# Hybrid decoder trunk on eight cores: a norm weight row spread by TensorE, a first key product placed earlier, splits moved from GpSimd to VectorE, and forget rows read from SBUF

## The chip, the cores and the metric

The kernel runs on the 8 cores of one Trainium2 chip, with the same program and different data on each core, and no traffic between cores. The metric is the device time of the slowest core in microseconds (us).

## The reference, cut to what matters

The input x has 1024 tokens of 1024 channels, float32. One layer is computed, with three sub-layers and residual adds, then a final norm:

```
h = rms_norm(x, mix_norm)                       # per token, over 1024 channels
z = h @ w_in   # a_b, a_c, a_u, q, k, v, f_logit(16), c_val, c_gate, 3 gates
y_a = (a_b * conv3(a_c * a_u)) @ w_out_a
log_f = log_sigmoid(f_logit + b_forget);  c = cumsum(log_f over tokens)
s = q k^T / 8 + c[query] - c[key], causal; softmax; o = p v       # 16 heads of 64
y_b = o @ w_out_b
y_c = silu(layer_norm(conv31(c_val * sigmoid(c_gate)) + bias)) @ w_out_c
x += (ga*y_a + gb*y_b + gc*y_c) @ w_o
x += memory cross-attention(rms_norm(x));  x += swiglu(rms_norm(x))
out = rms_norm(x, final_norm)
```

Core c computes the 128 output tokens of block c. Its x holds the tokens up to that block, padded in front to 1024 tokens; keys and values are computed for all of them, everything else for the last 128 (and the conv halos).

## The kernel before, in words

Arithmetic is float32 by parts: a value is split into a rounded float32r part `hi` (ScalarE, a copy that rounds) and the remainder `lo` (VectorE or GpSimd, a subtraction), and a product is the three matmuls hi*hi, hi*lo, lo*hi (PASSES).

Weights come as tiles of 128x1024 (512 KB), numbered in order of use. SP loads them (`load_tile`) into a ring of 5 raw slots at first; the load of tile n waits until tile n-5 has been split. ScalarE makes `w_hi` (`split_hi`, L295) and, one tile after the other, VectorE or GpSimd makes `w_lo` (`split_lo`, L300); `by_pool(n)` says which tiles are GpSimd's. Six split slots: `w_hi` of tile n waits for the product of tile n-6. `splits.before(m)` in an engine's program means: first do all of this engine's splits up to tile m+5. Tiles 0 to 8 are K, V, forget, Q, c_val, c_gate, a_c, a_u, a_b of the first pair of heads (T_K[0]=0, T_V[0]=1, T_F=2, T_Q[0]=3, T_C[0]=4 and 5, T_A[0]=6 to 8); from tile 9 (T_PAIR) on each further pair has 8 tiles, Q, K, V, c_val, c_gate, a_c, a_u, a_b.

Start. SP loads x in 8 blocks of 128 tokens, tiles 0 to 2 between them. For each block b: ScalarE squares and takes the root (`norm_square`, L399, L401), VectorE takes the reciprocal and scales by it and the norm weight row `prob[:, 0, :]` (`norm_scale`, L405, L410), TensorE transposes 8 times 128x128 into PSUM bank pair 2 + b % 2 (`norm_transpose`, L414), ScalarE copies the hi part into `h_t` (`rounded`, L421) and VectorE the lo part (`remainder`, L424). The norm weight row comes by a DMA on ScalarE's queue that reads the row 128 times; a second DMA there brings `par` (conv weights, biases). TensorE's order is written out by hand: transposes of blocks 0, 1, 2, then the key product over blocks 0 and 1 (`first_keys(0)`, 24 matmuls of 256 columns), transposes of block 3, the value product over blocks 0 and 1, and then, for each block, transposes and a product in turn. `norm_transpose(b)` waits for n_ready(b + 1) and, from block 2, for n_lo(b - 1).

Then the forget product (tile 2, `f_done`), the last keys and values, queries(0), the transposes of v, branch_c(0) and branch_a(0) (tiles 4 to 8), queries(1), and scores(0), which waits for qq, kk, the bias rows in kb and qb (`rows_in`), `ac_ready` and `ab_ready`. branch_a's tile 7 goes to the PSUM bank in which c_val stood and waits for `val_ready`; tile 8 waits for `cg_ready`. Beside it ScalarE and VectorE make the log of the forget gates (L892 to L896, L1145, L1148), the running sum (L1150) and its two parts `c_st` (16 partitions). GpSimd writes c_st to DRAM (`c_rows`) and reads the rows of a pair back into kb and qb with four DMAs. Then come 8 pairs of heads in the same pattern, and after them the gates, the out projections, cross-attention and the FFN.

VectorE's order around the first pair is L1247 to L1264, ScalarE's is L929 to L941, GpSimd's L482 to L513, TensorE's L632 to L658.

## Time and profile before

| | |
|---|---|
| time, median of 2 runs | 647.01 us (646.05 to 647.97) |
| the profiled execution | 645.64 us; its span on the slowest core, 5: 643.8 us |
| spans of cores 0 to 7 | 642.7, 643.0, 641.8, 641.8, 641.3, 643.8, 643.7, 640.0 us |
| TensorE busy | 605.7 us, 94% |
| VectorE busy | 506.1 us, 79% |
| ScalarE busy | 346.3 us, 54% |
| GpSimd busy | 40.4 us, 6% |

The profiled time is 1.84 us above the span of its slowest core. The trace is of all cores; where no core is named, the rows are core 5's. Times in rows are microseconds from the first instruction of the core, unless a column says ns.

### The profile page before, as it was taken

Reading aid. Unit: us, or ns where it says so; the run is one execution under the profiler, and the core shown is the slowest. Engines: PE = TensorE matmul, PEld = TensorE weight load, DVE = VectorE, ACT = ScalarE, POOL = GpSimd, SP = SyncE. Lnnn points to the kernel's source line nnn. Section 1 sums busy time; section 2 is a strip of 40 time slices with the busy share of each in tenths; the row PEclk is TensorE's granted clock in tenths of the full one; section 3 lists DMA queues with packets and bytes.
Section 4 is the critical chain, followed back from the end, with each engine's and each line's share of the span. In section 5 each row is a group of like instructions: output and inputs, shape, how many; then the busy total and the mean of one; then the engine's idle time right before and its main releaser. Section 6 shows DMA issues by size and latency. Waiting matters only on the chain.

```text
span 643.8 us, 8724 instructions; the slowest of 8 cores (640.0 to 643.8 us)
## 1 busy us (share of the span) xinstructions
PE 605.7 (94%) x3374; PEld 523.5 (81%) x3374; DVE 506.1 (79%) x790; ACT 346.3 (54%) x432; POOL 40.4 (6%) x64
## 2 busy tenths in 40 slices
PE   2899899999999999999999999599889999999996
PEld 1899888889889898898888988488668977888884
DVE  2854896986949949689598699799798749988895
ACT  4755642425325343354242555857587648767674
POOL 1341310100101001001010000000000000000000
PEclk9999799999999999999999999988899979888899
DMA  8921531603316125052161479998999978999900
GB/s 243 320 65 70 167 106 66 198 33 107 124 34 198 66 66 165 34 162 69 62 200 36 125 241 290 324 303 286 321 340 283 338 276 235 334 343 315 330 18 34
DMA packets 33562, 117.94 MB, mean 183 GB/s; under 512 B 4640, under 2 KB 4800, under 8 KB 33504
## 3 DMA queue, kind: packets, MB, share of 16 engines
q1 hardware_dynamic: 31104, 112.74, 54.4%
q0 software_dynamic: 2128, 3.96, 2.3%
q10 hardware_dynamic: 288, 0.68, 0.4%
q8 instruction: 27, 0.44, 0.3%
q14 instruction: 15, 0.12, 0.1%
HBM read 116.70 MB, written 0.66 MB: 182 GB/s over the span
## 4 chain that ended last, share of the span: by engine, by line
PE 77%; DVE 13%; DMA 5%; ACT 2%; issue 1%; SPq 0%; DVEq 0%; ACTq 0%
PE ps L322 30%; PE ps L355 21%; PE ps L339 9%; DVE w_lo L300 7%; PE ps L336 5%; DMA w_raw<-wt 5%; PE ps L414 5%; PE ps L626 3%; PE ps L611 2%; PE ps L678 1%; DVE prob L1150 1%; DVE pt L424 1%; ACT w_hi L295 1%; PE ps L794 1%; DVE gate L1196 1%
## 5 line engine op out<-in xcount | busy, mean ns | idle before, releaser
L322 PE MATMUL ps<-h_t,w_hi 128*128 128x512 f32 (+1 forms) x608 | 175.7, 374 | 0.0
L295 ACT ACTIVATE w_hi<-w_raw 128x1024 fp32r<-128x1024 f32 x134 | 139.9, 1057 | 48.1 <-PE ps L339 26.7
L300 DVE TENSOR_TENSOR w_lo<-w_raw,w_hi 128x1024 fp32r<-128x1024 f32 x128 | 156.0, 1230 | 11.1 <-ACT w_hi L295 10.4
L322 PEld LDWEIGHTS ps<-h_t,w_hi 128*128 128x128 f32 x608 | 109.1, 189 | 20.7
L322 PE MATMUL ps<-h_t,w_lo 128*128 128x512 f32 (+1 forms) x304 | 112.9, 372 | 0.0
L339 PE MATMUL ps<-h_t,w_hi 128*128 128x256 f32 (+2 forms) x384 | 94.3, 323 | 2.1 <-DVE u_pad L346 2.1
L336 PE MATMUL ps<-h_t,w_lo 128*128 128x128 f32 (+2 forms) x384 | 66.4, 255 | 0.0
L322 PEld LDWEIGHTS ps<-h_t,w_lo 128*128 128x128 f32 x304 | 57.3, 189 | 11.0
L339 PEld LDWEIGHTS ps<-h_t,w_hi 128*128 128x128 f32 x384 | 60.8, 197 | 2.3 <-DVE u_pad L346 2.3
L336 PEld LDWEIGHTS ps<-h_t,w_lo 128*128 128x128 f32 x384 | 62.7, 194 | 0.0
L355 PE MATMUL ps<-w_hi,n_t 128*128 128x512 f32 x176 | 62.3, 428 | 0.0
L300 DVE TENSOR_TENSOR w_lo<-raw_more,w_hi 128x1024 fp32r<-128x1024 f32 x36 | 43.2, 1221 | 6.9 <-ACT w_hi L295 6.9
L424 DVE TENSOR_TENSOR o_t<-ps,o_t 64x128 fp32r<-64x128 f32 (+1 forms) x18 | 6.0, 333 | 54.2 <-ACT o_t L421 54.0
L295 ACT ACTIVATE w_hi<-raw_more 128x1024 fp32r<-128x1024 f32 x36 | 37.7, 1054 | 12.6 <-PE ps L355 7.5
L355 PEld LDWEIGHTS ps<-w_hi,n_t 128*128 128x128 f32 x176 | 37.1, 211 | 8.0 <-DVE n_t L424 0.5
L912 ACT ACTIVATE v_t<-ps 128x1024 f32<-128x1024 f32 x8 | 8.2, 1028 | 64.0 <-PE ps L322 64.0
L1185 DVE SCALAR_TENSOR_TENSOR u_acc<-u_pad,par,u_acc 128x128 f32<-128x128 f32 x120 | 41.6, 347 | 0.0
L1185 DVE SCALAR_TENSOR_TENSOR u_odd<-u_pad,par,u_odd 128x128 f32<-128x128 f32 x112 | 38.8, 347 | 0.0
L355 PE MATMUL ps<-w_lo,n_t 128*128 128x512 f32 x88 | 37.3, 424 | 0.0
L949 ACT ACTIVATE prob<-ps,nmax 128x1024 f32<-128x1024 f32 x16 | 17.9, 1116 | 31.5 <-DVE nmax L1268 31.5
L421 ACT ACTIVATE kk<-ps 128x1024 fp32r<-128x1024 f32 x8 | 8.2, 1025 | 44.6 <-PE ps L322 44.6
L355 PE MATMUL ps<-w_hi,h_t 128*128 128x512 f32 x96 | 32.2, 411 | 0.0
(213 smaller groups left out, 1009.2 us busy)
## 6 DMA issues: line engine op xcount, KB each, us to landing
w_raw<-wt SPq DMA_DIRECT2D x134, 512.0 KB, 5.2
raw_more<-wt SPq DMA_DIRECT2D x36, 512.0 KB, 9.4
gate<-wt SPq DMA_DIRECT2D x10, 512.0 KB, 9.5
xin<-x SPq DMA_DIRECT2D x8, 512.0 KB, 14.6
raw_k<-wt SPq DMA_DIRECT2D x7, 512.0 KB, 8.9
raw_m<-wt SPq DMA_DIRECT2D x6, 512.0 KB, 8.6
row<-rows POOLq DMA_DIRECT2D x5, 512.0 KB, 8.9
merged<-wt SPq DMA_DIRECT2D x5, 512.0 KB, 10.0
```

The lines of the kernel that those rows point to most:

```text
L295: act.activation(weights(n)[HI], raw(n), ACT.Copy).then_inc(w_hi_done, 1)
L300: eng.tensor_tensor(lo, raw(n), hi.bitcast(F32), ALU.subtract).then_inc(w_lo_p if by_pool(n) else w_lo_v, 1)
L322: last = pe.matmul(o, w[a][:, kd * P:(kd + 1) * P], moving(i, kd, b), start=(kd == 0 and a == b), stop=(kd == KD - 1 and a == LO))
L336: pe.matmul(out[:, 0:tokens], w[LO][:, block], moving(kd)[:, HI, :], start=False, stop=False)
L339: last = pe.matmul(both, w[HI][:, block], moving(kd), start=(kd == 0), stop=(kd == KD - 1))
L355: last = pe.matmul(o, stationary[a], w[b][:, c], start=(first and a == b), stop=(final and a == LO))
L414: last = pe.transpose(ps[:, c0 + k * P:c0 + (k + 1) * P], src[:, k * P:(k + 1) * P], ident[:, :])
L424: v.tensor_tensor(dst, src, hi.bitcast(F32), ALU.subtract).then_inc(done, 1)
L611: pe.matmul(psum[2 + h][:, c], qq[head(h), a, :], kk[head(h), b, c], start=(a == b), stop=False)
L626: last = pe.matmul(psum[2][:, 0:2 * P], vh[:, a, j, :], pt[:, b, j, :], start=(j == 0 and a == b), stop=(j == TB - 1 and a == LO))
L949: act.activation(prob[:, h, :], psum[2 + h][:, :], ACT.Exp, bias=nmax[:, h:h + 1], accum_out=prob_sum[:, h:h + 1]).then_inc(e_ready, 1)
L1185: ins = v.scalar_tensor_tensor(acc, src, w, acc, ALU.mult, ALU.add)
```

## The change

- The norm weight row is loaded once, 4 KB into partition 0 of `u_flat`; two TensorE matmuls against a row of ones (float32, contraction over one partition, 512 columns each) spread it over 128 partitions in `psum[0]`, and ScalarE copies it to `prob[:, 0, :]` before its first square.
- `par` is loaded later, from ScalarE's queue after its fifth block.
- TensorE does `first_keys(0)` before the transposes of block 2. ScalarE and VectorE take the hi and lo parts of block 1 before block 2's square and scale.
- Tiles 4, 6 and 9 are split by VectorE, not GpSimd. GpSimd keeps tiles 0 to 2.
- The forget rows of the first pair are read straight from `c_st` in SBUF; the write to DRAM for the later pairs follows them.
- VectorE's and ScalarE's order of the first pair is new; ScalarE loads the table of Exp ahead of its wait for c_gate. Semaphores of the forget chain are merged.

```diff
--- before.py
+++ after.py
@@ -100,7 +100,7 @@
 
 def by_pool(n):
 
-    return n <= T_F or n in (T_C[0], T_A[0], T_PAIR)
+    return n <= T_F
 
 
 POOL_TILES = [0]
@@ -237,14 +237,14 @@
         n_sq, n_root, n_rstd, n_ready, n_trans, n_hi, n_lo = sems(
             "n_sq", "n_root", "n_rstd", "n_ready", "n_trans", "n_hi", "n_lo")
         val_ready, cg_ready, cg_exp, sig_step, u_ready = sems("val_ready", "cg_ready", "cg_exp", "sig_step", "u_ready")
-        f_done, f_abs, f_exp, f_ln, f_min, f_log, f_cum, c_hi, c_lo = sems(
-            "f_done", "f_abs", "f_exp", "f_ln", "f_min", "f_log", "f_cum", "c_hi", "c_lo")
-        bias_rows, q_rows, rows_in = sems("bias_rows", "q_rows", "rows_in")
+        f_done, f_act, f_dve, c_hi, c_lo = sems(
+            "f_done", "f_act", "f_dve", "c_hi", "c_lo")
+        rows_set, rows_in = sems("rows_set", "rows_in")
         q_ready, q_hi, q_lo, k_hi, k_lo, v_copied, v_trans, v_hi, v_lo = sems(
             "q_ready", "q_hi", "q_lo", "k_hi", "k_lo", "v_copied", "v_trans", "v_hi", "v_lo")
         s_ready, m_ready, e_ready, r_ready, p_ready, t_done, pt_hi, pt_lo, pv_done, o_hi, o_lo = sems(
             "s_ready", "m_ready", "e_ready", "r_ready", "p_ready", "t_done", "pt_hi", "pt_lo", "pv_done", "o_hi", "o_lo")
-        c_saved = sem("c_saved")
+        c_saved, gain_ps, gain_done = sems("c_saved", "gain_ps", "gain_done")
         conv_even, conv_odd, conv_done = sems("conv_even", "conv_odd", "conv_done")
         mean_ps, mean_done, xc_ready, sq_ready, var_ps, root_done, rstd_done, ln_ready = sems(
             "mean_ps", "mean_done", "xc_ready", "sq_ready", "var_ps", "root_done", "rstd_done", "ln_ready")
@@ -482,35 +482,36 @@
             pool.wait_ge(n_ready, TB)
 
             pool.wait_ge(w_lo_p, POOL_TILES[T_F + 1])
-            pool.memset(kb[:, :].bitcast(F32), 0.0).then_inc(bias_rows, 1)
-            pool.memset(qb[:, :].bitcast(F32), 0.0).then_inc(q_rows, 1)
-            pool.wait_ge(bias_rows, 1)
-            pool.wait_ge(q_rows, 1)
+            pool.memset(kb[:, :].bitcast(F32), 0.0).then_inc(rows_set, 1)
+            pool.memset(qb[:, :].bitcast(F32), 0.0).then_inc(rows_set, 1)
+            pool.wait_ge(rows_set, 2)
             for h in range(2):
                 bias = slice(h * DH, h * DH + ROWS)
-                pool.memset(kb[bias, :].bitcast(F32), 1.0).then_inc(bias_rows, 1)
-                pool.memset(qb[bias, :].bitcast(F32), -1.0).then_inc(q_rows, 1)
-
-            pool.wait_ge(bias_rows, 3)
-            pool.wait_ge(q_rows, 3)
+                pool.memset(kb[bias, :].bitcast(F32), 1.0).then_inc(rows_set, 1)
+                pool.memset(qb[bias, :].bitcast(F32), -1.0).then_inc(rows_set, 1)
+
+            pool.wait_ge(rows_set, 6)
             for h in range(2):
                 first = h * DH + ROW_PAD
                 pool.dma_start(kb[first:first + 1, :], pad).then_inc(pad_in, 16)
-            splits.before(T_PAIR - AHEAD)
 
 
             pool.wait_ge(c_hi, 1)
             pool.wait_ge(c_lo, 1)
-            pool.dma_start(c_rows, c_st.bitcast(F32)).then_inc(c_saved, 16)
             for e in range(PAIRS):
-                pool.wait_ge(*((s_ready, 2 * e) if e else (c_saved, 16)))
+                source = c_rows if e else c_st.bitcast(F32)
+                if e:
+                    pool.wait_ge(c_saved, 16)
+                    pool.wait_ge(s_ready, 2 * e)
                 for h in range(2):
                     n = 2 * e + h
                     ck, cq = h * DH + ROW_CK, h * DH + ROW_CQ
                     pool.dma_start(kb[ck:ck + 2, :].bitcast(F32),
-                                   c_rows[n:n + 1, :, :]).then_inc(rows_in, 16)
+                                   source[n:n + 1, :, :]).then_inc(rows_in, 16)
                     pool.dma_start(qb[cq:cq + 2, :].bitcast(F32),
-                                   c_rows[n:n + 1, :, OWN:]).then_inc(rows_in, 16)
+                                   source[n:n + 1, :, OWN:]).then_inc(rows_in, 16)
+                if e == 0:
+                    pool.dma_start(c_rows, c_st.bitcast(F32)).then_inc(c_saved, 16)
 
             pool.wait_ge(v_trans, PAIRS)
             load_row(R_GATE_B)
@@ -537,6 +538,11 @@
 
         @block_ctx.tensor
         def _(pe):
+            pe.wait_ge(const_done, 4)
+            pe.wait_ge(gain_in, 16)
+            for i, o in enumerate(halves(psum[0])):
+                last = pe.matmul(o, ones[0:1, :], u_flat[0:1, i * HALF:(i + 1) * HALF], start=True, stop=True)
+            last.then_inc(gain_ps, 1)
             pe.wait_ge(const_done, 6)
 
             def norm_transpose(b):
@@ -564,7 +570,7 @@
                 if e:
                     pe.wait_ge(v_lo, e)
                 else:
-                    pe.wait_ge(f_min, 1)
+                    pe.wait_ge(f_dve, 1)
                 last_tokens(T_Q[e], query_bank(e), P)
 
             def keys(e):
@@ -629,9 +635,10 @@
 
 
 
-            for b in range(3):
-                norm_transpose(b)
+            norm_transpose(0)
+            norm_transpose(1)
             first_keys(0)
+            norm_transpose(2)
             norm_transpose(3)
             first_values(0)
             norm_transpose(4)
@@ -861,24 +868,32 @@
 
                 act.activation(out_stat[:, 2:3], eps[:, 0:1], f)
 
-            act.dma_start(prob[:, 0, :], rows[R_MIX:R_MIX + 1, :].to_broadcast([P, D])).then_inc(gain_in, 16)
+            act.dma_start(u_flat[0:1, :], rows[R_MIX:R_MIX + 1, :]).then_inc(gain_in, 16)
             act.wait_ge(const_done, 4)
             load_table(ACT.Sqrt)
-            act.dma_start(par[:, :], params).then_inc(par_in, 16)
             splits = Splits(split_hi, act)
-
+            act.wait_ge(gain_ps, 1)
+            act.activation(prob[:, 0, :], psum[0][:, :], ACT.Copy).then_inc(gain_done, 1)
+
+
+            def block_hi(b):
+                act.wait_ge(n_trans, b + 1)
+                rounded(act, window(b, HI), by_block(psum[2 + b % 2]), n_hi)
 
             for b in range(TB + 1):
+                if b == 2:
+                    block_hi(b - 1)
                 if b < TB:
                     act.wait_ge(x_loaded[b], 16)
                     norm_square(act, b, xin[:, b, :], prob[:, 1, :])
                 if b == 1:
                     splits.before(T_K[0] - AHEAD)
-                if b:
-                    act.wait_ge(n_trans, b)
-                    rounded(act, window(b - 1, HI), by_block(psum[2 + (b - 1) % 2]), n_hi)
+                if b and b != 2:
+                    block_hi(b - 1)
                 if 2 <= b <= 3:
                     splits.before(b - 1 - AHEAD)
+                if b == 4:
+                    act.dma_start(par[:, :], params).then_inc(par_in, 16)
             act.wait_ge(const_done, 6)
             rounded(act, ident_r[:, :], ident[:, :], const_r)
             rounded(act, mask_r[:, :], mask_f[:, :], const_r)
@@ -889,11 +904,11 @@
             r = slice(0, NH)
             act.wait_ge(f_done, 1)
             act.wait_ge(par_in, 16)
-            act.activation(prob[r, 0, :], psum[2][r, :], ACT.Abs, bias=par[r, C_BF:C_BF + 1]).then_inc(f_abs, 1)
-            act.wait_ge(f_abs, 1)
-            act.activation(prob[r, 1, :], prob[r, 0, :], ACT.Exp, scale=-1.0).then_inc(f_exp, 1)
-            act.wait_ge(f_exp, 1)
-            act.activation(prob[r, 0, :], prob[r, 1, :], ACT.Ln, bias=ones[r, 0:1]).then_inc(f_ln, 1)
+            act.activation(prob[r, 0, :], psum[2][r, :], ACT.Abs, bias=par[r, C_BF:C_BF + 1]).then_inc(f_act, 1)
+            act.wait_ge(f_act, 1)
+            act.activation(prob[r, 1, :], prob[r, 0, :], ACT.Exp, scale=-1.0).then_inc(f_act, 1)
+            act.wait_ge(f_act, 2)
+            act.activation(prob[r, 0, :], prob[r, 1, :], ACT.Ln, bias=ones[r, 0:1]).then_inc(f_act, 1)
 
             def queries_hi(e):
                 splits.before(T_Q[e])
@@ -928,16 +943,16 @@
 
             splits.before(T_K[0] + 1)
             values_out(0)
-            splits.before(T_Q[0])
-            act.wait_ge(f_cum, 1)
+            splits.before(T_V[0] + 1)
+            act.wait_ge(f_dve, 3)
             rounded(act, c_st[:, HI, :], prob[r, 1, :], c_hi)
-            splits.before(T_C[0])
+            splits.before(T_F + 1)
             keys_hi(0)
-            splits.before(T_C[0] + 1)
             values_hi(0)
             queries_hi(0)
-            splits.before(T_A[0])
-            splits.before(T_A[0] + 1)
+            splits.before(T_Q[0] + 1)
+            load_table(ACT.Exp)
+            splits.before(T_C[0] + 1)
             gate_exp(0)
             for e in range(PAIRS):
                 for h in range(2):
@@ -1129,26 +1144,31 @@
             splits = Splits(split_lo, v, lambda n: not by_pool(n))
 
 
-            v.wait_ge(gain_in, 16)
+            v.wait_ge(gain_done, 1)
+            def block_lo(b):
+                v.wait_ge(n_hi, b + 1)
+                remainder(v, window(b, LO), by_block(psum[2 + b % 2]), window(b, HI), n_lo)
+
             for b in range(TB + 1):
+                if b == 2:
+                    block_lo(b - 1)
                 if b < TB:
                     if b >= 2:
                         v.wait_ge(n_trans, b - 1)
                     norm_scale(v, b, xn[:, b % 2, :], xin[:, b, :], prob[:, 0, :])
-                if b:
-                    v.wait_ge(n_hi, b)
-                    remainder(v, window(b - 1, LO), by_block(psum[2 + (b - 1) % 2]), window(b - 1, HI), n_lo)
+                if b and b != 2:
+                    block_lo(b - 1)
             r = slice(0, NH)
             splits.before(0)
-            v.wait_ge(f_abs, 1)
+            v.wait_ge(f_act, 1)
             v.wait_ge(par_in, 16)
-            v.tensor_scalar(u_flat[r, :], psum[2][r, :], par[r, C_BF:C_BF + 1], 0.0, ALU.add, ALU.min).then_inc(f_min, 1)
-            v.wait_ge(f_min, 1)
-            v.wait_ge(f_ln, 1)
-            v.tensor_tensor(prob[r, 0, :], u_flat[r, :], prob[r, 0, :], ALU.subtract).then_inc(f_log, 1)
-            v.wait_ge(f_log, 1)
+            v.tensor_scalar(u_flat[r, :], psum[2][r, :], par[r, C_BF:C_BF + 1], 0.0, ALU.add, ALU.min).then_inc(f_dve, 1)
+            v.wait_ge(f_dve, 1)
+            v.wait_ge(f_act, 3)
+            v.tensor_tensor(prob[r, 0, :], u_flat[r, :], prob[r, 0, :], ALU.subtract).then_inc(f_dve, 1)
+            v.wait_ge(f_dve, 2)
             v.tensor_tensor_scan(prob[r, 1, :], ones[r, 0:1].to_broadcast([NH, T]), prob[r, 0, :], 0.0,
-                                 ALU.mult, ALU.add).then_inc(f_cum, 1)
+                                 ALU.mult, ALU.add).then_inc(f_dve, 1)
 
             def queries_sum(e):
                 v.wait_ge(gemm_done, T_Q[e] + 1)
@@ -1244,21 +1264,22 @@
                 v.wait_ge(ab_ready, e + 1)
                 v.tensor_tensor(a_y[:, e, :], a_y[:, e, :], a_acc[:, :], ALU.mult).then_inc(y_ready, 1)
 
-            splits.before(T_Q[0])
+            splits.before(T_K[0] + 1)
             queries_sum(0)
             v.wait_ge(c_hi, 1)
             remainder(v, c_st[:, LO, :], prob[r, 1, :], c_st[:, HI, :], c_lo)
-            splits.before(T_C[0])
             branch_c_val(0)
-            splits.before(T_C[0] + 1)
+            splits.before(T_V[0] + 1)
             branch_c_gate(0)
-            keys_lo(0)
+            splits.before(T_F + 1)
+            values_lo(0)
             branch_a_c(0)
             queries_lo(0)
-            values_lo(0)
+            splits.before(T_Q[0] + 1)
             branch_a_input(0)
+            keys_lo(0)
             branch_a_b(0)
-            splits.before(T_A[0] + 1)
+            splits.before(T_C[0] + 1)
             branch_c_input(0)
             splits.before(T_A[0] + 2)
             queries_sum(1)
```

## Rows read from the trace of the kernel before

**Rows 1.** Busy us by stretch, core 5: PE, PEld, DVE, ACT, POOL, clock, DMA.

```profile
60.00:70.00 10.00, 7.86 (x63) 7.66 (x62) 10.00 (x7) 8.11 (x10) 4.09 (x3) 0.95 0.59 161
70.00:80.00 10.00, 10.00 (x64) 9.45 (x63) 7.98 (x13) 4.16 (x5) 2.20 (x5) 0.71 0.44 144
```

**Rows 2.** Chain of waits at the start, core 5: start, duration, what.

```profile
18.13 1.97 PE ps L414 x8
20.10 3.38 PE ps L322 x24
23.48 0.87 PE ps L414 x8
24.35 2.81 PE ps L322 x24
```

**Rows 3.** DMA issues: line, queue, count, KB, median us to landing.

```profile
prob<-rows ACTq DMA_DIRECT2D x1, 512.0 KB, 7.6
...
kb<-pad POOLq DMA_DIRECT2D x2, 4.0 KB, 2.4
```

**Rows 4.** Instructions at the start, core 7: start, duration, engine, line.

```profile
7.31 1.06 ACT L399 ACTIVATE prob<-xin 128x1024 f32<-128x1024 f32 x1 [4.62 <-DMA xin<-x]
...
9.10 1.28 DVE L410 SCALAR_TENSOR_TENSOR xn<-xin,stat,prob 128x1024 f32<-128x1024 f32 x1
...
10.53 3.65 PE L414 MATMUL ps<-ident,xn 128*128 128x128 f32 x16 [10.53 <-DVE xn L410]
```

**Rows 5.** The same, core 5, at the start and at the column sums.

```profile
8.17 1.06 ACT L399 ACTIVATE prob<-xin 128x1024 f32<-128x1024 f32 x1 [5.47 <-DMA xin<-x]
...
14.12 1.01 ACT L421 ACTIVATE h_t<-ps 128x1024 fp32r<-128x1024 f32 x1
...
23.78 1.88 DVE L410 SCALAR_TENSOR_TENSOR xn<-xin,stat,prob 128x1024 f32<-128x1024 f32 x1
...
427.82 1.95 PE L678 MATMUL ps<-part,ones 128*128 128x128 f32 x16
```

**Rows 6.** Chain of waits of the forget gates, core 5.

```profile
53.14 1.12 ACT prob L892
...
59.15 4.37 DVE prob L1150
```

**Rows 7.** The first line of the same chain on core 7.

```profile
51.59 1.12 ACT prob L892
```

**Rows 8.** Chain of waits from the forget gates to scores(0), core 0.

```profile
53.31 1.11 ACT prob L892
...
69.84 4.12 DMA c_rows<-pt
...
75.75 1.64 DMA qb<-c_rows
...
77.74 0.98 PE ps L611 x6
```

**Rows 9.** VectorE in order of time around scores(0), core 5.

```profile
63.45 2.32 DVE L300 TENSOR_TENSOR w_lo<-w_raw,w_hi 128x1024 fp32r<-128x1024 f32 x2
...
66.03 3.06 DVE L424 TENSOR_TENSOR pt<-prob,pt 16x1024 fp32r<-16x1024 f32 x1
...
82.22 2.35 DVE L1268 TENSOR_REDUCE nmax<-ps 128x1 f32<-128x1024 f32 x2
```

**Rows 10.** GpSimd's split of tile 9 and its write of the rows, core 5.

```profile
65.64 2.38 POOL L300 TENSOR_TENSOR w_lo<-w_raw,w_hi 128x1024 fp32r<-128x1024 f32 x1 [4.26 <-ACT w_hi L295]
69.67 0.52 POOL L504 DMA_DIRECT2D c_rows<-pt  x1 [1.65 <-DVE pt L424]
```

**Rows 11.** TensorE in order of time, core 5: tiles 6 and 7, scores.

```profile
66.14 0.47 PE L339 MATMUL ps<-h_t,w_hi 128*128 128x260 f32 x2
...
69.55 0.58 PE L339 MATMUL ps<-h_t,w_hi 128*128 128x260 f32 x1 [2.14 <-DVE u_pad L346]
...
78.16 0.96 PE L611 MATMUL ps<-kk,qq 64*128 64x512 f32 x6
```

## Prediction

> **What bounds the kernel now.** I read the busy times by stretch first. TensorE is busy 94% of the span, and on core 5 nearly all of its idle time ahead of the gates lies in two places: before 20.10 us, where it has transposes alone to do [rows 2], and between 60 and 70 us [rows 1]. Elsewhere in the eight pairs it works without a gap, so what these two places lose is lost at the end, and what they win is won there. The chain of waits tells what holds each. At the start it is x, its norm and its transposes: the first key product begins at 20.10, behind the transposes of block 2 [rows 2]. In the second place TensorE waits 2.14 us for c_val, which stands in VectorE's queue behind the running sum, two splits and c_lo [rows 9, 11]. The reader should also see what comes behind that wait: from 70 to 80 us TensorE is 100% busy at a mean granted clock of 0.71 [rows 1], so part of the stretch ran at 1.2 GHz and not at 2.4. Some cores lose less to the clock and wait instead for the forget rows: on core 0 the chain runs through the write to DRAM, 4.12 us, and the read back, 1.64 us, into the scores [rows 8].
>
> Let F be the end of the forget product. It is 53.12 on core 5 [rows 6], 53.31 on core 0 [rows 8], 51.57 on core 7 [rows 7]. Scores(0) starts at F + 25.0 on core 5 (78.16 - 53.12) [rows 6, 11] and at F + 24.4 on core 0 [rows 8]. So the change is two sums: what it does to F, and what it does to the 25 us behind it.
>
> **The start.** Removed: a row read 128 times, 512 KB, landed 7.6 us after issue [rows 3], and par, ahead of x. x's block 0 now has the DMA engines for itself; it was squared at 7.31 on core 7 and 8.17 on core 5 [rows 4, 5], and I expect it some 2 us earlier. But ScalarE now first copies the spread row, and its whole queue stands behind that, with VectorE and TensorE behind it. The row: issue at 0.8, landing 2.4 later as the 4 KB pad row does [rows 3] at the least and as late as block 0 does at the most; I take 3.7, since x's packets share the engines. The spread: two float32 matmuls of 512 columns. The column sums are the same work, 16 instructions of 128 columns in 1.95 us at 2.4 GHz [rows 5]: 2048 columns either way, if each of the two matmuls becomes two instructions, as there (8 matmuls, 16 instructions). At the start TensorE runs slower: 8 transposes take 1.97 against 0.87 later [rows 2]. So 3.5 us at 1.2 GHz, 1.7 at 2.4; I take 3.5, as it has been idle. The copy out of PSUM takes 1.0 [rows 5]. The first square starts at 3.7 + 3.5 + 1.0 = 8.2: for core 5 no change, for core 7 0.9 us late. The 2 us that the DMAs give are eaten by the spread.
>
> The Trainium skill (FP8 and Floating Point Precision, TensorE Precision Notes) says true FP32 takes four passes through the array. The trace agrees as far as it shows two instructions for each such matmul, and by one pass in place of four the spread would end about 2.6 us sooner. The skill (DMA: Bandwidth & Descriptors, Anatomy of one DMA) gives a fixed cost of about 2.0 us; by that the row would land at 2.8 and the sum of the start would be 0.9 us better.
>
> From the square on, core 7's rows give the steps: square to scale 1.8, to transposes 3.2, blocks 0 and 1 transposed by 3.2 + 3.65 = 6.9 [rows 4]; hi of block 1, which no longer waits for the square of block 2, 1.0 [rows 5]; lo 1.2 (half of the pair) [rows 9]. first_keys(0) starts at 8.2 + 6.9 + 1.0 + 1.2 = 17.3, and not at 20.10. It takes 2.81 at 2.4 GHz and 3.38 with its first part at 1.2 [rows 2]; after a pause of 2.4 us it will start slow for longer, 4.2. Block 2's transposes end at 17.3 + 4.2 + 0.9 = 22.4, against 20.10.
>
> Now what is late next. Block 4's transposes wait for its scale, and ScalarE squares block 4 only behind the hi part of block 2 and split 2. Before, from the end of block 2's transposes, 20.10, to that scale's end, 23.78 + 1.88 = 25.66, were 5.6 us [rows 2, 5]. TensorE had 3.38 + 0.87 + 2.81 = 7.1 us of work to cover them [rows 2]. With the key product moved ahead it has 0.87 + 2.81 = 3.7: a bubble of 1.9 us is opened, and first_keys(1) needs the lo part of block 3, queued behind that scale, 1.2 more, 0.9 of it under the transposes. So first_keys(1) starts at 22.4 + 5.6 + 1.2 = 29.2. On core 5 it started at 24.35 + 2.81 + 0.87 = 28.0. From there all is as before (each block 0.87 + 2.81). F moves by +1.2 on core 5, to 54.3; the other cores come to the same time, as the spread and not x sets it: +1.0 on core 0 and +2.7 on core 7 [rows 7, 8], which has 3.8 us to spare in the end (spans 640.0 and 643.8). The bounds: -1.7 if the spread runs at 2.4 GHz, -0.9 for an early row, +1.5 if it lands with block 0.
>
> **The second place.** VectorE's chain up to the running sum is the same: it ends at F + 10.4 [rows 6]. Then a split (tile 6, was GpSimd's) 1.15, q_f 0.35, c_lo. c_lo took 3.06 for 1024 elements in which a split takes 1.16 [rows 9]; GpSimd's split of tile 9 ran from 65.64 to 68.02 beside it [rows 10]. With no split on GpSimd I give it 1.2 (1.2 to 3.1). c_val is ready at F + 10.4 + 1.15 + 0.35 + 1.2 + 0.4 = 13.5, against 16.4 (69.50) [rows 11]. TensorE comes there at 69.55 - 2.14, F + 14.3 [rows 11]: the wait of 2.14 is gone. What is late next: tile 7 is split only after c_val, at F + 14.6, a wait of 0.3; then c_gate 0.45, tile 8 16.0, values_lo 17.1, a_c and q_lo 17.7, tile 9 18.85, a_pad and its product 19.5, k_lo 20.65, a_b 21.0. Tile 7 takes 4 x 0.47 = 1.9 [rows 11], so tile 8 runs from 16.5 to 18.35, queries(1) waits 0.5 for tile 9's split, ends at 20.7, and the scores wait 0.35 for a_b: they start at F + 21.05, not F + 25.0. Of these 3.9 us, 2.1 less the new 1.15 are waits, and 3.0 are the clock, if pauses of 0.3 to 0.5 us leave it at 2.4 GHz.
>
> The forget rows: four issues from SBUF, 0.5 us each as the write's [rows 10], after c_lo (F + 13.0), last issue at 15.6, landing 2.4 later, F + 18: 3 us ahead of the scores. They cost nothing; at DRAM's way, 4.1 more, they would hold the scores until F + 22 [rows 8], so this edit is worth 1 us and only together with VectorE's order. The row loads of pair 1 and the DRAM write queue behind on GpSimd, which has until ScalarE's first pt, 11 us later. SP: the load of tile 11 waits for tile 6's split (F + 11.5, was 8.3), that of 14 for tile 9's (18.9, was 14.9); they land some 4 us later and are used by values(1) and later: hidden by keys(1), 11.25 us. ScalarE's table load stands in a pause. par is needed at F, 25 us after its issue. The merged semaphores cost 0.
>
> Behind the scores VectorE does split 10, c's sigmoid, splits 11 to 13 and q_f, 6.5 us, then the maximum at F + 27.5, against 29.1 (82.22) [rows 9]. TensorE has keys(1) as cover until F + 34.7; the probabilities are there at 32.8. pt's lo parts come at F + 47.1, TensorE wants them at 47.7. Tight, but no loss.
>
> **Sum** on core 5: +1.2 - 3.9 = -2.7 us; core 0 +1.0 - 3.3 = -2.3 (scores at F + 24.4 before). Core 5 stays the slowest: span 641.1, time 645.64 - 2.7 = 642.9 for the profiled run, which stood 1.4 under the median; for the median 647.0 - 2.7 = 644.3.
>
> **Rivals.** (A) The clock falls all the same. The three new waits, 1.15 us in all, stand within 7 us, where one wait of 2.14 was followed by 3 us of loss [rows 1]. If they are enough, the 3.0 us stay lost and the start's +1.2 is paid: -0.9 + 1.2 = +0.3, and with c_lo at 3.1, which adds 0.4 to the waits after c_val, +0.7: 647.7, slower. It decides when the three waits and VectorE's delay add up to as much idle as before. For it: every split is VectorE's now. Against it: each wait is short. (B) The start gains: the spread at 2.4 GHz, the row early, the key product warm. Then 1.7 + 0.9 off, F at -1.4 and the sum -5.3: 641.7. For it: 2 us of DMA really go. Against it: TensorE has done nothing before, and the bubble before block 4 stands in the code. (C) The start is not ScalarE's but still x's: the removed DMAs give nothing, as the engines start slowly anyway; then block 0 lands as before and the sum is as forecast on core 5, 643 to 645. It can't be told by the time.
>
> **How the numbers follow.** Forecast with C 0.6, 642.8 to 645.8; A 0.2, 647.7; B 0.2, 641.7. The range 641.2 to 648.0 takes in both ends. A change of 2% is 13 us, about what a measurement of this kernel can tell from no change; both places together hold less, so faster 0.01, same 0.98, slower 0.01.
>
> **What would show it.** At the start: two or four float32 matmuls ending near 7.2, the first square at 8.2 on all cores, first_keys(0) near 17.3, an idle TensorE of 1.5 to 2 us before block 4's transposes, F near 54.3. Behind: no wait for u_pad, waits for w_lo of 0.3 and 0.5, c_lo at 1.2, a granted clock of 1.00 from F + 7 to F + 27, scores at F + 21. The prediction is wrong if the clock falls there, if the spread is short, or if VectorE is late at pt.

## The result, and the profile of the changed kernel

The changed kernel took 644.47 us (median of 29 runs), the kernel before 646.94 us on the same chip (28 runs). The ratio is 0.9963, 95% interval 0.9952 to 0.9975, or -2.4 us where -2.7 was forecast. The total agrees, but its two terms were both off, in opposite directions, one of them by more than a microsecond. In many executions, of any of the kernels, two or more cores ran at a lower granted clock and took 10 us and more longer; the differences of spans in the experiments leave such cores out, while the ratios of t2_first, pool_splits, changed_again and row_behind_x_k contain them.

In the profiled execution (645.34 us) the spans of two of the cores are these; the columns are named in the rows themselves.

```profile
core 4: 643.4 us, clock 0.949
core 5: 638.1 us, clock 0.951
```

Core 5 is no longer the slowest. The cores differ in how they come through the time after 400 us, which the change doesn't touch, and there core 4 lost some 5 us more than the others this time. To compare places, the starts on all eight cores are better than the span of one.

**The start.** The timeline of core 5 of the changed kernel: start, duration, engine, line, operands, and in brackets the idle time before it with what ended it.

```profile
0.77 0.47 ACTq L871 DMA_DIRECT2D u_acc<-rows  x1
...
2.98 3.75 PE L544 MATMUL ps<-u_acc,ones 1*128 1x512 f32 x4 [2.98 <-DMA u_acc<-rows]
...
6.76 1.02 ACT L876 ACTIVATE prob<-ps 128x1024 f32<-128x1024 f32 x1 [3.99 <-PE ps L544]
7.69 1.05 ACT L399 ACTIVATE prob<-xin 128x1024 f32<-128x1024 f32 x1
...
10.89 3.65 PE L414 MATMUL ps<-ident,xn 128*128 128x128 f32 x16 [4.16 <-DVE xn L410]
...
16.91 0.51 PE L322 MATMUL ps<-h_t,w_hi 128*128 128x256 f32 x2 [2.37 <-DVE h_t L424]
...
21.15 2.14 PE L414 MATMUL ps<-ident,xn 128*128 128x128 f32 x16
...
28.03 1.61 PE L414 MATMUL ps<-ident,xn 128*128 128x128 f32 x8 [1.90 <-DVE xn L410]
...
33.36 1.03 PE L414 MATMUL ps<-ident,xn 128*128 128x128 f32 x8
```

These answer to [rows 2, 4, 5]. The first square has no bracket: ScalarE went from the copy straight to it, so x had been there. The pause of 2.37 stands before the first key product, and the bubble of 1.90 before the transposes of block 4. What the reader should see is behind the bubble. Those 8 transposes take 1.61, where such a group took 0.87 [rows 2] (1.04 counted from its own start, as here), and the next transposes start 5.33 us after them; in the kernel before one block took 0.87 + 2.81 = 3.68 [rows 2]. On core 0 the same bubble costs less:

```profile
21.21 1.91 PE L414 MATMUL ps<-ident,xn 128*128 128x128 f32 x16
...
27.85 1.09 PE L414 MATMUL ps<-ident,xn 128*128 128x128 f32 x8 [1.92 <-DVE xn L410]
31.90 1.03 PE L414 MATMUL ps<-ident,xn 128*128 128x128 f32 x8
```

There the next transposes come 4.05 us later. The stretches of core 5 say why (columns as in [rows 1]):

```profile
20.00:30.00 10.00, 8.10 (x58) 7.89 (x57) 7.12 (x7) 5.87 (x10) 3.16 (x2) 0.84 0.91 289
30.00:40.00 10.00, 10.00 (x81) 10.00 (x80) 6.67 (x8) 5.41 (x9) 1.48 (x3) 0.91 0.00 0
...
60.00:70.00 10.00, 10.00 (x85) 10.00 (x84) 9.36 (x10) 9.23 (x11) 2.49 (x5) 1.00 0.19 60
70.00:80.00 10.00, 10.00 (x76) 8.85 (x75) 9.90 (x15) 5.80 (x8) 1.44 (x3) 1.00 0.69 222
```

In the second line TensorE is busy throughout at a mean granted clock of 0.91: part of it ran at 1.2 GHz, behind the bubble.

**The second place.** The last two lines are the mirror of [rows 1]: no idle time, and 1.00 in place of 0.95 and 0.71. The chain of VectorE on core 5, with GpSimd's first row load and the first scores:

```profile
61.82 2.28 DVE L1170 TENSOR_TENSOR_SCAN prob<-ones,prob 16x1024 f32<-16x1024 f32 x1
64.03 1.19 DVE L300 TENSOR_TENSOR w_lo<-w_raw,w_hi 128x1024 fp32r<-128x1024 f32 x1
65.14 0.40 DVE L346 TENSOR_REDUCE q_f<-ps 128x128 f32<-128x256 f32 x1
65.48 1.20 DVE L424 TENSOR_TENSOR pt<-prob,pt 16x1024 fp32r<-16x1024 f32 x1
66.61 0.47 DVE L346 TENSOR_REDUCE u_pad<-ps 128x160 f32<-128x320 f32 x1
...
67.31 0.51 POOL L509 DMA_DIRECT2D kb<-pt  x1 [23.96 <-DVE pt L424]
...
75.53 0.96 PE L617 MATMUL ps<-kk,qq 64*128 64x512 f32 x6
...
81.30 2.35 DVE L1289 TENSOR_REDUCE nmax<-ps 128x1 f32<-128x1024 f32 x2
```

The running sum takes 2.28 where it took 4.37 [rows 6]; c_lo (`pt<-prob,pt`) 1.20 where it took 3.06 [rows 9]. The scores have no bracket: they waited for nothing, where [rows 8] shows core 0 on the forget rows.

F, the end of the forget product, is read on each core as the start of the first forget activation (L907; L892 before), and the scores as the first L617 (L611 before). On core 5:

```profile
55.81 1.10 ACT L907 ACTIVATE prob<-ps,par 16x1024 f32<-16x1024 f32 x1 [8.22 <-PE ps L322]
```

Over eight cores F was 53.0 and is 55.7. From F to the scores were 24.4 to 25.2 us, mean 24.9; now it is 19.73 on every core, within 0.01. So the scores start at 75.43 and not at 77.88: +2.7 - 5.15 = -2.4 us, the measured difference. From these scores to those of the last pair it is 292.15 us on every core of both kernels, within 0.02: there nothing was won or lost. The 2.7 is one execution's, and the experiments put the cost of the start nearer 1.9.

### The profile page after: what moved, and what is told of

It reads as the page before. It is cut to its first block, busy times and chain, and to the rows that moved or that the text cites. A ratio compares the mean times of both kernels' runs of the same rounds, so it can differ in the third digit from the quotient of the medians.

```text
span 643.4 us, 8740 instructions; the slowest of 8 cores (637.7 to 643.4 us)
## 1 busy us (share of the span) xinstructions
PE 606.6 (94%) x3378; PEld 521.4 (81%) x3378; DVE 504.4 (78%) x793; ACT 346.8 (54%) x434; POOL 33.8 (5%) x61
## 4 chain that ended last, share of the span: by engine, by line
PE 77%; DVE 14%; DMA 4%; ACT 3%; issue 1%; SPq 0%; DVEq 0%; ACTq 0%
PE ps L322 30%; PE ps L355 18%; PE ps L339 10%; DVE w_lo L300 7%; PE ps L336 6%; PE ps L414 5%; PE ps L632 3%; DMA raw_more<-wt 2%; PE ps L617 2%; DMA w_raw<-wt 1%; ACT w_hi L295 1%; PE ps L685 1%; PE ps L544 1%; PE ps L801 1%; PE ps L619 1%
## 5 line engine op out<-in xcount | busy, mean ns | idle before, releaser
L300 DVE TENSOR_TENSOR w_lo<-w_raw,w_hi 128x1024 fp32r<-128x1024 f32 x131 | 158.0, 1219 | 11.8 <-ACT w_hi L295 11.3
L322 PEld LDWEIGHTS ps<-h_t,w_hi 128*128 128x128 f32 x608 | 109.8, 190 | 23.7 <-DVE h_t L424 3.1
L339 PE MATMUL ps<-h_t,w_hi 128*128 128x256 f32 (+2 forms) x384 | 92.0, 317 | 0.0
L336 PE MATMUL ps<-h_t,w_lo 128*128 128x128 f32 (+2 forms) x384 | 65.1, 251 | 0.0
L424 DVE TENSOR_TENSOR o_t<-ps,o_t 64x128 fp32r<-64x128 f32 (+1 forms) x18 | 6.0, 333 | 51.9 <-ACT o_t L421 51.7
L295 ACT ACTIVATE w_hi<-raw_more 128x1024 fp32r<-128x1024 f32 x36 | 37.6, 1053 | 13.5 <-PE ps L355 7.7
L421 ACT ACTIVATE kk<-ps 128x1024 fp32r<-128x1024 f32 x8 | 8.2, 1025 | 43.0 <-PE ps L322 43.0
```

The costliest lines, as they stand in the source:

```text
L295: act.activation(weights(n)[HI], raw(n), ACT.Copy).then_inc(w_hi_done, 1)
L300: eng.tensor_tensor(lo, raw(n), hi.bitcast(F32), ALU.subtract).then_inc(w_lo_p if by_pool(n) else w_lo_v, 1)
L322: last = pe.matmul(o, w[a][:, kd * P:(kd + 1) * P], moving(i, kd, b), start=(kd == 0 and a == b), stop=(kd == KD - 1 and a == LO))
L336: pe.matmul(out[:, 0:tokens], w[LO][:, block], moving(kd)[:, HI, :], start=False, stop=False)
L339: last = pe.matmul(both, w[HI][:, block], moving(kd), start=(kd == 0), stop=(kd == KD - 1))
L421: act.activation(dst, src, ACT.Copy, scale=scale).then_inc(done, 1)
```

## The experiments

A difference below is the mean span of all cores with a granted clock above 0.97, less the same mean of the kernel before on the same chip (40 to 92 core spans of each experiment, 132 to 203 of the kernel before; one standard error is 0.3 to 0.4 us). The experiments ran on three chips. The ratio of whole executions stands beside the difference with its interval. F and F to scores are from one profile of each, over eight cores; the kernel before was profiled on the first chip alone.

| kernel | F, mean | F to scores | scores, mean | scores against before | difference of spans | ratio [95%] |
|---|---|---|---|---|---|---|
| before | 53.0 | 24.4 to 25.2 | 77.9 | | | |
| changed (first chip) | 55.7 | 19.73 | 75.4 | -2.4 | | 0.9963 [0.9952, 0.9975] |
| start_only | 55.1 | 23.7 to 24.9 | 79.5 | +1.7 | +1.75 | 1.0021 [0.9991, 1.0051] |
| pair_only | 53.3 | 19.73 | 73.0 | -4.9 | -5.0 | 0.9927 [0.9900, 0.9954] |
| t2_first | 52.3 | 19.73 | 72.0 | -5.9 | -5.65 | 0.9997 [0.9878, 1.0115] |
| pool_splits | 54.7 | 23.3 to 25.1 | 78.7 | +0.8 | +2.8 | 1.0198 [1.0146, 1.0249] |
| changed_again | 54.7 | 19.73 | 74.4 | -3.5 | -2.85 | 1.0001 [0.9939, 1.0063] |
| row_behind_x | 52.0 | 19.73 | 71.7 | -6.1 | -6.5 | 0.9890 [0.9855, 0.9924] |
| row_behind_x_k | 56.2 | 19.73 | 75.9 | -2.0 | -2.7 | 1.0105 [1.0070, 1.0141] |
| dve_splits | 53.2 | 22.3 to 23.9 | 76.3 | -1.6 | -1.2 | too few executions |
| rows_dram | 54.5 | 19.7 to 20.9 | 74.8 | -3.0 | -2.5 | 0.9956 [0.9936, 0.9976] |
| old_order | 55.7 | 21.1 to 21.7 | 77.0 | -0.9 | -1.7 | 0.9978 [0.9957, 0.9999] |
| pool_tile6 | 55.2 | 20.86 to 20.87 | 76.0 | -1.8 | -1.5 | 0.9980 [0.9954, 1.0006] |
| row_behind_x2 | 51.7 | 19.73 | 71.4 | -6.4 | -6.5 | 0.9897 [0.9872, 0.9922] |

But for pool_splits, the start of the scores in one profile tells the difference of spans within 0.9 us. That is the table's first lesson: this kernel has two places, and the time is set by when the scores start. The 292.15 us from the first to the last pair's scores hold in twelve of the fourteen profiles. The exceptions are pool_splits, 1.3 to 2.6 us more on all cores, and dve_splits, 1.5 us more on six: the two in which the scores run at the lower clock.

Most of what is left is the scatter of F. The seven profiles with the changed start as it is have F means of 54.5 to 55.7, mean 55.1; the three with the start of before have 53.0 to 53.3, mean 53.15. So the start costs some 1.9 us, and with these two means in place of the single ones, and the time lost behind the scores added for the two exceptions, all twelve differences of spans are met within 0.6 us.

**start_only**: the changed kernel with all that concerns the pair as before.

```
-    return n <= T_F
+    return n <= T_F or n in (T_C[0], T_A[0], T_PAIR)
...
-                source = c_rows if e else c_st.bitcast(F32)
+                source = c_rows
...
-            splits.before(T_K[0] + 1)
+            splits.before(T_Q[0])
             queries_sum(0)
```

> The changed kernel with everything around the first pair as before (splits of tiles 4, 6, 9 on GpSimd, forget rows by DRAM, the old orders of VectorE and ScalarE); the start is the changed one. Theory 1, from the two traces: the start costs time, as the end of the forget product moves from 53.1 to some 55.5 us on core 5; the idle 2.1 us before tile 7 and the slow clock behind it stay. Time +1.5 to +3 us against before, ratio 1.002 to 1.005. Rival: the start is neutral or a gain, as the DMAs taken away bring x earlier; ratio 0.996 to 1.001.

**pair_only**: the changed kernel with the start as before (row by its 128-fold read, par early, block 2 ahead of the first key product and the order of block 1's parts with it).

```
-            act.dma_start(u_flat[0:1, :], rows[R_MIX:R_MIX + 1, :]).then_inc(gain_in, 16)
+            act.dma_start(prob[:, 0, :], rows[R_MIX:R_MIX + 1, :].to_broadcast([P, D])).then_inc(gain_in, 16)
...
-            norm_transpose(0)
-            norm_transpose(1)
+            for b in range(3):
+                norm_transpose(b)
             first_keys(0)
-            norm_transpose(2)
```

> The kernel before at the start (row read 128 times, par early, transposes of block 2 ahead of the first key product), changed only around the first pair. Theory 1: scores(0) starts 19.8 us after the forget product's end and not 25.0, all of it kept to the end: -4.5 to -5.5 us, ratio 0.991 to 0.993, better than the whole change (0.9963). Rival: the gain is that of the whole change, -2.4 us, ratio 0.996, and the start gives and takes nothing.

The start costs 1.75 us and the pair wins 5.0, both as expected here. They add up to -3.25, where the whole change measured -2.85 (changed_again), the same within the errors. Both are further from zero than the forecast's +1.2 and -3.9.

**changed_again**: the changed kernel, with no edit.

> The changed kernel itself on the chip of the experiments. Theory 1, from the start alone (+1.75 us in the mean span of undisturbed cores) and the first pair alone (-5.0): the two add, -3.2 us, mean span of undisturbed cores some 628.2 against 631.4. Rival: they do not add, since the start changed and the first pair changed share a wait: 0 or -5 us.

**t2_first**: the changed kernel, with the transposes of block 2 and the order of the parts of block 1 as before; the spread stays.

```
-            norm_transpose(0)
-            norm_transpose(1)
+            for b in range(3):
+                norm_transpose(b)
             first_keys(0)
-            norm_transpose(2)
...
-                if b == 2:
-                    block_hi(b - 1)
```

> The changed kernel with the transposes of block 2 ahead of the first key product again, and ScalarE's and VectorE's order of block 1 as before. Theory 1: the bubble of 1.9 us before block 4's transposes goes, and the slow clock behind it on five of the eight cores; first_keys(1) starts near 27 us and not 29.0 to 31.2; ratio to before 0.990 to 0.993. Rival: the early key product is worth what it moved, 2.8 us, and without it the kernel is slower than the changed one: ratio 0.998 to 1.001.

It is the answer to the start. The waits of TensorE up to 54 us, first of the changed kernel, core 5 (engine, line, what it waited for: us in total, times, longest):

```profile
PE ps L414 <- DVE xn L410: 6.1, 2, 4.2
PE ps L544 <- DMA u_acc<-rows: 3.0, 1, 3.0
PE ps L322 <- DVE h_t L424: 2.4, 1, 2.4
```

then of t2_first, core 5, with the transposes of blocks 2, 4 and 5 and one stretch:

```profile
PE ps L414 <- DVE xn L410: 6.5, 2, 4.2
PE ps L544 <- DMA u_acc<-rows: 2.6, 1, 2.6
...
16.49 1.97 PE L414 MATMUL ps<-ident,xn 128*128 128x128 f32 x8 [2.36 <-DVE xn L410]
...
26.38 1.03 PE L414 MATMUL ps<-ident,xn 128*128 128x128 f32 x8
...
30.07 1.03 PE L414 MATMUL ps<-ident,xn 128*128 128x128 f32 x8
...
20.00:30.00 10.00, 10.00 (x81) 10.00 (x81) 7.37 (x9) 6.52 (x12) 2.40 (x1) 1.00 0.88 300
```

The order of before has a pause of 2.36 as well, only in another place: before block 2, where the changed one pauses 2.37 before the key product. But no bubble follows, since block 2 is transposed at 16.5 and the chain from it to block 4's scale ends in time. Block 5's transposes start at 30.07 instead of 33.36. The early key product fills one pause and opens another, and the second one is followed, on some cores, by work at the lower clock. The bubble's own length is the larger part: in changed_again only two of the eight cores lost to the clock behind it, and t2_first was still 2.8 us faster.

**row_behind_x, row_behind_x2**: as t2_first, but without the spread: the 128-fold read of the row is queued on SP behind block 0 of x. **row_behind_x_k**: the same with the early key product kept.

```
                 sp.dma_start(xin[:, b, :], x[b * P:(b + 1) * P, :]).then_inc(x_loaded[b], 16)
+                if b == 0:
+                    sp.dma_start(prob[:, 0, :], rows[R_MIX:R_MIX + 1, :].to_broadcast([P, D])).then_inc(gain_in, 16)
...
-            for i, o in enumerate(halves(psum[0])):
-                last = pe.matmul(o, ones[0:1, :], u_flat[0:1, i * HALF:(i + 1) * HALF], start=True, stop=True)
...
-            act.activation(prob[:, 0, :], psum[0][:, :], ACT.Copy).then_inc(gain_done, 1)
```

> The changed kernel with the norm weight row again read 128 times by DMA, but on SP's queue behind x's block 0 and not beside it; no spread by TensorE, par late, transposes of block 2 ahead of the first key product. Theory 1: the spread on TensorE and its copy on ScalarE hold the first square until 6.2 to 7.6 us, though block 0 lands at 4.2 to 5.3; without them the square starts at the landing, the row is there when the scale wants it, and first_keys(1) starts near 25 us: -7 us against before, 1.4 less than with the spread (t2_first, -5.65 in the mean of undisturbed cores). Rival: x's later blocks and tile 0 come later by the 512 KB and set the start: the same time as t2_first or slower.

> As row_behind_x, with the first key product ahead of the transposes of block 2 as in the changed kernel. Theory 1: block 4's transposes wait 1.9 us for their scale again and the clock falls behind them on most cores; 2.5 to 4 us slower than row_behind_x. Rival: with x early the early key product pays: the same or faster than row_behind_x.

> The changed kernel with the norm row by its 128-fold read queued on SP behind block 0 of x, no spread by TensorE, and the transposes of block 2 ahead of the first key product; a second measurement, beside the others. It stood 6.5 us below the kernel before, against 2.85 of the changed kernel. If that difference is the key product's place and the spread, it repeats at -6.9 to -6.0, and the first key product of block 1 starts near 26 to 27 us. If it was the chance of one chip's landing times of x, -5.5 to -4.5.

row_behind_x and row_behind_x_k differ by the key product's place (and the order of block 1's parts) alone, and by 3.8 us. The same edit on the kernel with the spread makes 5.65 - 2.85 = 2.8. So the early key product costs some 3 to 4 us, whichever way the row comes. With it gone, the spread and the late par together are worth 0.65 against the old start (t2_first against pair_only, about 0.3 of error), and the read behind block 0 some 0.9 more, across two chips. Core 5 of row_behind_x2 at the start:

```profile
4.14 1.06 ACT L399 ACTIVATE prob<-xin 128x1024 f32<-128x1024 f32 x1 [1.89 <-DMA xin<-x]
...
8.29 1.94 PE L414 MATMUL ps<-ident,xn 128*128 128x128 f32 x8 [8.29 <-DVE xn L410]
```

Block 0 is there at 4.14, and the first transposes start at 8.29, not at 10.89. row_behind_x is the fastest version, 6.5 us below the kernel before on both chips (7 had been expected) and some 3.6 below the changed kernel.

**pool_splits**: the changed kernel with the three splits back on GpSimd.

```
-    return n <= T_F
+    return n <= T_F or n in (T_C[0], T_A[0], T_PAIR)
...
                 pool.dma_start(kb[first:first + 1, :], pad).then_inc(pad_in, 16)
+            splits.before(T_PAIR - AHEAD)
```

> The changed kernel with tiles 4, 6 and 9 split by GpSimd as before; VectorE's order is the changed one less these three. Theory 1: the running sum, two inputs in SBUF, is slowed by GpSimd's split beside it: 4.4 us again and not 2.3, c_lo up to 3.1; VectorE does three splits (3.4 us) less, so scores(0) starts within 1 us of the changed kernel's and the time is within 1 us, ratio to before 0.995 to 0.998. Rival: the running sum takes 2.3 us here too, its length has another cause, and the kernel is faster than the changed one by 1 to 2 us.

The running sum came as the first theory had it, the time did not: it was slower than every theory said. Core 3, GpSimd, VectorE and TensorE:

```profile
58.67 2.54 POOL L300 TENSOR_TENSOR w_lo<-w_raw,w_hi 128x1024 fp32r<-128x1024 f32 x1 [13.80 <-ACT w_hi L295]
59.00 4.36 DVE L1171 TENSOR_TENSOR_SCAN prob<-ones,prob 16x1024 f32<-16x1024 f32 x1
...
64.48 1.21 DVE L424 TENSOR_TENSOR pt<-prob,pt 16x1024 fp32r<-16x1024 f32 x1 [0.81 <-ACT pt L421]
...
68.43 2.59 POOL L300 TENSOR_TENSOR w_lo<-w_raw,w_hi 128x1024 fp32r<-128x1024 f32 x1 [7.22 <-ACT w_hi L295]
70.97 0.55 POOL L510 DMA_DIRECT2D kb<-pt  x1
...
77.03 1.65 PE L618 MATMUL ps<-kk,qq 64*128 64x512 f32 x6 [3.81 <-DMA qb<-pt]
```

Two things are to be seen. The running sum is 4.36 again, beside a split of GpSimd. And GpSimd's split of tile 9 waits 7.22 us for its hi part, which is late in ScalarE's new order; the row loads stand behind it in GpSimd's queue, c_lo having been ready at 65.7. The scores wait 3.0 to 4.8 us for the rows, and on six of the eight cores they then start at the lower clock (1.47 to 1.65 where 0.96 is usual). The 1.3 to 2.6 us more up to the last pair's scores are that later loss, which the start of the scores in the table doesn't contain: +0.8 and some 1.6, where +2.8 was measured.

**pool_tile6**: the same for tiles 4 and 6 alone, with tile 9 on VectorE.

```
-    return n <= T_F
+    return n <= T_F or n in (T_C[0], T_A[0])
...
+            splits.before(T_PAIR - AHEAD)
```

> The changed kernel, with the splits of tiles 4 and 6 on GpSimd; tile 9 stays on VectorE, so no split stands ahead of the row loads late in GpSimd's queue. GpSimd's split of tile 6 runs beside the running sum. If the running sum is doubled by that split, it takes 4.3 to 4.4 us, and 2.3 where the split of tile 6 falls elsewhere. VectorE then wins 1.2 us for tile 6's split and loses 2.1, so c_val is 0.9 us later at F + 11.7, still ahead of TensorE's need at about F + 14: no wait and -3.3 to -2.4. The rival is that any split on GpSimd costs a wait of TensorE of 1 us or more and the clock with it, as tile 9's did by the late row loads: -1 to +2.

Core 3:

```profile
58.28 2.55 POOL L300 TENSOR_TENSOR w_lo<-w_raw,w_hi 128x1024 fp32r<-128x1024 f32 x1 [13.79 <-ACT w_hi L295]
58.60 4.37 DVE L1171 TENSOR_TENSOR_SCAN prob<-ones,prob 16x1024 f32<-16x1024 f32 x1
...
64.09 1.21 DVE L424 TENSOR_TENSOR pt<-prob,pt 16x1024 fp32r<-16x1024 f32 x1 [0.81 <-ACT pt L421]
...
71.32 0.36 PE L339 MATMUL ps<-h_t,w_hi 128*128 128x256 f32 x1 [0.40 <-DVE w_lo L300]
```

The running sum is 4.36 to 4.37 on all eight cores, as on every core of every kernel with tile 6 on GpSimd, and 2.28 on every core of those without. The time was -1.5, not the -3.3 to -2.4 I expected: c_lo, and c_val behind it, is not 0.9 later but 1.8 (c_lo ends at 65.30: 65.30 - 52.59 = F + 12.7, against F + 10.9 on core 5 of the changed kernel; it also waits 0.81 for its hi part, L421, which begins only when the sum is done), and the scores start at F + 20.87 and not 19.73. The time lies between the theory and its rival. Set row by row against core 5 of the changed kernel, TensorE falls behind in three steps: 0.36 us at tile 7 (F + 13.9), whose split VectorE now ends 1.8 us later, 0.64 at tile 9 (F + 18, the wait of 0.40 above) and 0.14 before the scores.

**dve_splits**: the kernel before, with nothing but the three splits moved to VectorE. **rows_dram**: the changed kernel with the first pair's rows from DRAM. **old_order**: the changed kernel with VectorE's and ScalarE's order of before.

```
-    return n <= T_F or n in (T_C[0], T_A[0], T_PAIR)
+    return n <= T_F
...
-            splits.before(T_PAIR - AHEAD)
```

```
-                source = c_rows if e else c_st.bitcast(F32)
+                source = c_rows
+                pool.wait_ge(c_saved, 16)
```

```
-            splits.before(T_K[0] + 1)
+            splits.before(T_Q[0])
             queries_sum(0)
...
-            splits.before(T_V[0] + 1)
+            splits.before(T_C[0] + 1)
             branch_c_gate(0)
```

> The kernel before with one edit: tiles 4, 6 and 9 are split by VectorE and not by GpSimd; orders, forget rows by DRAM and start as before. Theory 1: the running sum takes 2.3 us and not 4.4, c_lo 1.2 and not 3.1, so c_val is ready before TensorE comes for it although VectorE has three splits more; the wait of 2.1 us and most of the slow clock go, the forget rows come late by 1 to 1.5 us: -3 to -4 us against before. Rival: the gain comes from the new order of VectorE, and this edit alone, with c_val behind one split more, gains less than 1 us or loses.

> The changed kernel, with the forget rows of the first pair fetched from c_rows in DRAM, behind their write, as before. The changed kernel stood 2.85 us below the kernel before on undisturbed cores. By the prediction the direct rows are worth 1 us, as the DRAM way would hold the scores until F + 22. By the trace of the changed kernel c_lo ends near F + 10.4, some 2.5 us sooner than the prediction had it, so the rows by DRAM land near F + 10.4 + 0.5 + 4.0 + 2 + 2.6 = F + 19.5, where the scores start at F + 19.8: then nothing to 0.3 us is lost, and the kernel stands at -2.9 to -2.5. A rival, from the kernel with nothing but the splits moved, where the scores waited 1.1 to 2.6 us for these rows and the clock fell behind it on some cores: -1.5 to 0.

> The changed kernel, with the order of VectorE and ScalarE in the first pair as it was before; the three splits stay on VectorE and the forget rows come from SBUF. If the gain behind F comes from taking the splits off GpSimd (a running sum of 2.3 us and not 4.4) and the direct rows, the order is worth only the waits of some 0.5 and 0.4 us that stood ahead of c_val and a tile where nothing but the splits was moved: -2.5 to -1.9. If the order is what keeps TensorE fed, a wait of over 1 us shows between F + 12 and F + 20 and the granted clock falls behind it, 2 to 3 us more: -0.5 to +1.

The first scores of core 4 in dve_splits, then in rows_dram:

```profile
77.81 1.65 PE L610 MATMUL ps<-kk,qq 64*128 64x512 f32 x6 [2.60 <-DMA qb<-c_rows]
```

```profile
76.07 0.96 PE L616 MATMUL ps<-kk,qq 64*128 64x512 f32 x6 [1.06 <-DMA qb<-c_rows]
```

dve_splits won 1.2 us where its theory had 3 to 4, rows_dram came as expected, and old_order at -1.7 is near its theory (-2.5 to -1.9) and not its rival. With the splits moved and nothing else, F to the scores is 23.05 in the mean: the wait for c_val shrinks to 0.5, and the way through DRAM takes its place, 1.1 to 2.7 us. Two cores waited 1.1 us and lost nothing behind it, six waited 1.7 to 2.7 and lost 1.5 more to the lower clock (1.65 on core 4 above). With the new order and the DRAM way it is 20.3 (waits of 0 to 1.1), with the direct rows and the old order 21.3, with both 19.73. So the direct rows are worth 0.6 us at the scores beside the new order and 1.8 beside the old one (23.05 - 21.26); the order 1.5 beside the direct rows. The edits behind F are not a sum of separate gains: each takes away what would be late next.

## Why the prediction was right, and where it failed

**Row, spread, copy: right.** The row landed 2.2 us after its issue on core 5 and 3.1 on core 4 (2.98 and 3.84, forecast 3.7), the spread took 3.75 (3.5), the copy 1.02 (1.0). The first square stood at 7.69 on core 5, 8.22 on core 7 and 8.54 on core 4, forecast 8.2. The first key product started at 16.91 (17.3) and took 4.45 (4.2). The profile gives a granted clock of 1.00 for the spread's stretch; that it ran at 1.2 GHz is read from its length alone, 3.75 where as many columns took 1.95 [rows 5]. The 2.0 us that the prediction took from the Trainium skill (DMA: Bandwidth & Descriptors, Anatomy of one DMA) is that section's fixed cost of a DMA from GpSimd's queue; this one went by ScalarE's and took 0.2 to 1.1 more.

**The bubble: right in place and size, wrong in its consequence.** 1.90 against 1.9, block 4's transposes at 28.03 against 28.0. The step that failed is the next: "From there all is as before (each block 0.87 + 2.81)". I had charged the pause of 2.4 with slow work behind it (4.2 for the key product, not 2.81) and not the bubble of nearly the same length 11 us later. On cores 1, 2, 3, 5 and 7 the transposes behind it took 1.60 to 1.76 and the key product 3.7 to 3.9; block 5's transposes on core 5 came at 33.36, where the forecast's steps give 29.2 + 2.81 = 32.0. That is 1.35 of the 1.5 us by which F was late (55.81, forecast 54.3). On cores 0, 4 and 6 the transposes took 1.09 and the next came 4.05 behind them, as forecast (28.0 to 32.0), and on cores 0 and 6 F is 54.35 and 54.38, the forecast's 54.3. So the cores did not come "to the same time": F lies between 54.35 and 57.40, and in t2_first, where there is no bubble, between 51.4 and 53.3.

**The DMAs taken from the start.** Rival C is out: x was there before the spread copy was done, and with nothing in its way its block 0 was squared at 4.14 on core 5 and 4.68 on core 4 (row_behind_x2), on core 5 4.0 us ahead of [rows 5]. "Some 2 us earlier" was too little. Most of this gain is spent on the spread, as the prediction had it.

**c_val: right in direction, the term mis-sized.** The step was "VectorE's chain up to the running sum is the same: it ends at F + 10.4". It ended at 64.10 - 55.81 = F + 8.3: the 4.37 of [rows 6] was put in as the instruction's own length. I saw that c_lo's 3.06 was a split's neighbour and not its own work, and did not ask the same of the running sum. The kernel before has, on core 5, this split of tile 6:

```profile
58.83 2.55 POOL L300 TENSOR_TENSOR w_lo<-w_raw,w_hi 128x1024 fp32r<-128x1024 f32 x1 [13.79 <-ACT w_hi L295]
```

It ends at 61.38, and the running sum, started 0.3 us after its start, ends at 63.52 [rows 6], 2.14 later: about its own 2.28. GpSimd's split of tile 9 ends at 68.02 [rows 10], and c_lo at 69.09 [rows 9], 1.07 later: about its own 1.20. So VectorE's instruction didn't run at half speed; it stood until GpSimd's was done, and the profile counts the standing as its duration. In the changed kernel c_val was ready at 67.08, F + 11.3 and not 13.5, and the three waits of 0.3, 0.5 and 0.35 never came: scores at F + 19.73 and not 21.05, which is those 1.15 and a little. The clock at 1.00 was as forecast.

The Trainium skill (SBUF — State Buffer, "SBUF: two separate sides") states this rule: VectorE and GpSimd have a pair of SBUF ports in common, held as an exclusive lock for a whole instruction, so that a VectorE instruction with two SBUF inputs blocks while a GpSimd one that reads SBUF holds it. The trace agrees; in both places GpSimd's had begun first (58.83 and 59.15, 65.64 and 66.03). Were the ports shared at half speed each, the running sum would have ended near 62.5 (1.1 of its 2.28 done by 61.38) and c_lo near 68.2; they ended at 63.52 and 69.09. In pool_splits and pool_tile6 the sum ends 2.15 and 2.14 behind GpSimd's split as well (63.36 - 61.21, 62.97 - 60.83).

**The forget rows.** "3 us ahead of the scores" held: the last issue stood at 68.81 and such a load landed 3.6 later (the median), 72.4, and the scores began at 75.53. "Worth 1 us" was 0.6 at the scores and 0.3 in the spans (2.85 - 2.54, error 0.5), as c_lo came 2 us sooner than I had it.

**Behind the scores.** The maximum came at F + 25.5 (forecast 27.5), and pt's lo parts held nothing up.

**The sum.** The terms were +1.2 and -3.9 on core 5. By the starts on all cores of that profile they are +2.7 and -5.15; over all profiles the first is +1.9, and alone, start_only gave +1.75 and pair_only -5.0. The misses, +0.6 to +1.5 and -1.1 to -1.25, run against each other, so the agreement of the total confirms neither: in part it is luck. "Core 5 stays the slowest" was wrong.

**The rivals.** A (the clock falls all the same) did not occur, as the waits it needs weren't there, so it was not put to the test; pool_splits and dve_splits, where the scores wait for rows and then start at the lower clock, show the mechanism at waits of 1.7 us and more. B (the start gains) failed in its conditions: the spread took 3.75 on every core and the key product was slow. It had half a truth: the lighter start gains 0.65, but only once the early key product is undone.

**The clock behind the bubble.** The bubbles are of the same length on all cores of the changed kernel (1.90 to 1.94), so the length doesn't decide whether the clock falls. The other profiles with the early key product say more. Eight of them, this one included, make 64 cores. On 31 the next transposes started 5.3 us behind the bubble, on 33 some 4.05; on seven of the latter the bubble was split in two, 1.07 and 0.66. What TensorE did ahead of the bubble goes with it. On 27 cores the 16 transposes of blocks 2 and 3 took longer than 1.91, so they began at the lower clock (2.14 on core 5, 1.91 on core 0), and all 27 were slow behind the bubble; of the other 37 only 4 were. Why it goes so, and what sets those 4 apart, stays open. A forecast needs both outcomes, each with a chance near one half: 1.3 us a core.
